# Loads of weight chunks in the last four chunk steps: one in flight instead of two

## The edit

In the paced range SyncE waits, before it issues a load, for the landing of the load just in front of it in the order, where it waited for that of the one before that. Order, buffers, sizes and all else stay.

```diff
             for at, n in enumerate(order):
                 b, before = raw_of[n], raw_after[n]
                 if at in paced:
-                    landed = order[at - 2]
+                    landed = order[at - 1]
                     sp.wait_ge(w_loaded[raw_of[landed]], 16 * raw_fills[landed])
                 if before is not None:
                     sp.wait_ge(*released(before))
```

## The program it belongs to

```python
for l in range(DEPTH):                                   # DEPTH = 1
    h = h + 0.5 * swiglu_ffn(rmsnorm(h, n1), w_gate1, w_up1, w_down1)      # D_FF = 2816
    h = h + hybrid_mixer(h, ...)
    h = h + 0.5 * swiglu_ffn(rmsnorm(h, n2), w_gate2, w_up2, w_down2)
return rmsnorm(h, final_norm_w)

# hybrid_mixer
proj = rmsnorm(h) @ w_in       # q, k, v, out-gate, beta, decay, gMLP u and v, gates A and B
y_a  = (rmsnorm(gated_delta_rule_chunked(q, k, v, ...)) * silu(g_out)) @ dn_w_o
y_b  = (gelu(u) * (W_s @ layernorm(gelu(v)) + b)) @ gm_w_o
out  = (sigmoid(gate_a) * y_a + sigmoid(gate_b) * y_b) @ w_out
```

## Baseline

| | |
|---|---|
| time, median of 3 runs | 1418.32 us (1402.69 to 1418.81) |
| time of the profiled execution | 1400.91 us |
| its span, slowest core (all cores 1391.4 to 1399.1) | 1399.1 us |
| PE busy | 1351.7 us (97%) |
| DVE busy / ACT busy / POOL busy | 757.0 / 552.7 / 139.9 us |
| chain of waits: PE / DVE / ACT / DMA | 87% / 6% / 2% / 2% |
| DMA busy share, mean rate over the span | queue of SyncE 37.1%, 120 GB/s |
| PE busy, 1100 to 1150 and 1150 to 1200 us | 48.69 and 47.94 of 50 us |
| DMA share, 1100 to 1150 and 1150 to 1200 us | 0.67 and 0.60 |

### One profiled run, no edit

One profiled execution on the slowest core, in us unless ns is written; L12 is line 12 of the kernel. 1 busy time (PEld: TensorE's weight loads), 2 busy tenths in 40 slices (PEclk: granted clock), 3 DMA queues, 4 the chain that ended last, 5 costly groups with the idle time before them and its releaser, 6 DMA issues.

```text
span 1399.1 us, 25266 instructions; the slowest of 8 cores (1391.4 to 1399.1 us)
## 1 busy us (share of the span) xinstructions
PE 1351.7 (97%) x10746; PEld 1065.0 (76%) x10746; DVE 757.0 (54%) x1249; ACT 552.7 (40%) x823; POOL 139.9 (10%) x174
## 2 busy tenths in 40 slices
PE   6999999999999999999999999999988999999997
PEld 4788888888877888887888788787777765654786
DVE  4543444344758774454454335556865543423897
ACT  4422223132456732322342233345552352232785
POOL 1000000000275200000000000113411011010000
PEclk9999999999999999999999999999999999999999
DMA  5333233332342122222222322222315766447895
GB/s 164 119 93 103 90 105 91 100 96 75 107 142 91 62 90 91 77 69 84 82 70 79 89 76 69 61 91 76 91 56 156 221 192 195 137 152 256 260 334 203
DMA packets 47344, 167.75 MB, mean 120 GB/s; under 512 B 5280, under 2 KB 5424, under 8 KB 47232
## 3 DMA queue, kind: packets, MB, share of 16 engines
q1 hardware_dynamic: 45792, 161.31, 37.1%
q0 software_dynamic: 1296, 4.56, 1.0%
q10 hardware_dynamic: 144, 0.26, 0.0%
HBM read 165.58 MB, written 0.52 MB: 119 GB/s over the span
## 4 chain that ended last, share of the span: by engine, by line
PE 87%; DVE 6%; ACT 2%; issue 2%; DMA 2%; SPq 0%; DVEq 0%; ACTq 0%
PE acc L1366 21%; PE acc L1368 20%; PE acc L1367 20%; PE acc L1415 8%; PE aux L1580 2%; PE aux L1570 2%; DVE w_lo L927 1%; PE acc L1386 1%; PE acc L1388 1%; PE acc L1387 1%; PE acc L1400 1%; DVE acc L1032 1%; PE aux L1622 1%; PE aux L1525 1%; DMA w_raw<-in_w_dn 1%
## 5 line engine op out<-in xcount | busy, mean ns | idle before, releaser
L629 ACT ACTIVATE w_hi<-w_raw 128x1024 fp32r<-128x1024 f32 (+1 forms) x236 | 245.1, 1041 | 564.9 <-PE acc L1368 548.4
L927 DVE TENSOR_TENSOR w_lo<-w_raw,w_hi 128x1024 fp32r<-128x1024 f32 (+1 forms) x202 | 240.4, 1201 | 53.5 <-ACT w_hi L629 53.0
L1366 PE MATMUL acc<-hh,w_hi 128*128 128x512 f32 (+1 forms) x664 | 266.8, 402 | 1.0 <-DVE dn_S L1163 1.0
L1366 PE MATMUL acc<-xh,w_hi 128*128 128x512 f32 (+1 forms) x648 | 258.7, 399 | 1.4 <-DVE w_lo L927 0.7
L1367 PE MATMUL acc<-hl,w_hi 128*128 128x512 f32 (+1 forms) x664 | 259.5, 391 | 0.0
L1368 PE MATMUL acc<-hh,w_lo 128*128 128x512 f32 (+1 forms) x664 | 259.2, 390 | 0.0
L1367 PE MATMUL acc<-xl,w_hi 128*128 128x512 f32 (+1 forms) x648 | 253.1, 391 | 0.0
L1368 PE MATMUL acc<-xh,w_lo 128*128 128x512 f32 (+1 forms) x648 | 253.0, 390 | 0.0
L1366 PEld LDWEIGHTS acc<-hh,w_hi 128*128 128x128 f32 (+1 forms) x664 | 124.7, 188 | 29.0 <-DVE dn_S L1163 1.4
L1368 PEld LDWEIGHTS acc<-hh,w_lo 128*128 128x128 f32 (+1 forms) x664 | 124.8, 188 | 27.2
L1367 PEld LDWEIGHTS acc<-hl,w_hi 128*128 128x128 f32 (+1 forms) x664 | 124.9, 188 | 26.1 <-issue 1.3
(11 more groups left out here) (290 smaller groups left out, 1586.0 us busy)
## 6 DMA issues: line engine op xcount, KB each, us to landing
w_raw<-in_w_gate SPq DMA_DIRECT2D x44, 512.0 KB, 3.7
w_raw<-in_w_up SPq DMA_DIRECT2D x44, 512.0 KB, 3.7
w_raw<-in_w_gu SPq DMA_DIRECT2D x44, 512.0 KB, 6.5
w_raw<-in_w_mix SPq DMA_DIRECT2D x40, 512.0 KB, 4.4
w_raw<-in_w_down SPq DMA_DIRECT2D x32, 512.0 KB, 3.7
w_raw<-in_w_dn SPq DMA_DIRECT2D x22, 512.0 KB, 11.6
w_raw<-in_w_k SPq DMA_DIRECT2D x16, 512.0 KB, 3.8
w_raw<-in_w_v SPq DMA_DIRECT2D x16, 512.0 KB, 3.7
```

Source lines behind the costliest of these rows:

```text
L629: A(his[b][:, 0:w], raws[r][:, 0:w], ACT.Copy).then_inc(w_hi_done, 1)
L927: TT(los[b][:, 0:w], raws[r][:, 0:w], his[b][:, 0:w].bitcast(f32), sub).then_inc(w_ready, 1)
L1366: MM(o, hi[:, k, :], a[:, k, part], start=(k == 0), stop=False)
```

## Expected

TensorE was taken to bound the kernel, with loads running ahead; serial loads would take over the path. Growth of 24 us to the last yb piece plus 3 us for the gu2 burst, on 1418, gave 1445 us, range 1418 to 1464.

## On the chip

Run time went up by 2.2%.

The changed kernel takes 1437.77 us (median of 4 runs, lowest 1436.20), the kernel before 1418.57 us (median of 4, 1402.69 to 1418.94). The ratio is 1.0223, 95% interval [1.0154, 1.0292]: slower; whether by more than 2% stays open, since the interval holds 1.02. Timed again on another chip the ratio was 1.0222 [1.0194, 1.0251]. The ratios leave out executions in which the cores of one die ran longer at a lower granted clock, such as one of 1483.67 us of the changed kernel (cores 0 to 3 at 0.94 to 0.96). The profiled executions lie further apart, 1400.91 and 1437.14 us; why is told under the point on the base.

What follows compares the result with a forecast made beforehand.

Steps and rivals of the forecast that it cites:

- this mechanism: Projections: one load in flight is slower than TensorE's use, about 3 us a load; the lead is eaten up, loads become the path.
- The duration of a serial load: Paced 512 KB loads: 3.4 to 3.7 us travelling alone, estimated at 3.7 us each with the wait and the issue.
- The start of the chain: SyncE's queue: the last q load is issued at 1066.8 us, set by buffers and unchanged, with 56 loads behind it.
- The growth up to the last yb piece: Projections: last yb load lands about 1282 us, its matmuls having begun near 1258 us; the path grows by 24 us.
- The part behind it: After the projections: eight gu2 loads, issued in a burst ahead of wo, may cost 3 us more.
- The base: Whole kernel: the growth of 27 us is added to 1418 us, giving 1445 us.
- The way out that did not come: Paced loads: at 3.4 us throughout they end at 1260.6 us, the lead covers nearly all, and the time is 1422 us.

## Afterwards

### Why the prediction was right, and where it was off

**The main cause.** With one load in flight, a piece of 512 KB arrives every 3.88 us (57 landings in 221.05 us, each issued 0.02 us after the one in front has landed). Before, TensorE's use called for one every 2.9 us: it took the 40 projection pieces in 140.6 us, and eight loads of ya, a later projection, stand between theirs (the forecast counted seven). The lead of the loads, the pieces landed before their use, was gone at the first wait, at 1129 us, and from then on the chain of landings set the end of the stretch: the last matmul of the branch projection yb started at 1293.1 instead of 1259.8 us. With each of the eight ya loads allowed to overlap the load in front, and all others one at a time, half of this came back (15.4 us late in place of 30.9, medians over cores). The forecast named this mechanism, and its range and direction held; several of its terms were off.

**The duration of a serial load.** Predicted: 3.4 to 3.7 us, 3.7 with wait and issue, plus 4 us in all for GpSimd's constant loads. Measured: median 3.6, mean 3.88 with everything; 57 of them took 221 us instead of the 215 of the estimate. The two slow ones beside the constant loads (5.81 and 6.24 us) cost 5 us above the median, about the 4 us foreseen; what was missing are eleven others of 4.2 to 5.0 us, 11 us above it. A chain adds up means, and a table of medians hides that tail. The Trainium skill, page "SBUF — State Buffer", section "The DMA setup-cost knee", gives a load a fixed part of about 2 us and bytes at 436 GB/s, which makes an estimate of 3.2 us for 512 KB. The 57 loads of the trace took 3.36 us and more, so all of them lie above that estimate.

**The start of the chain.** Predicted: the last q load goes out at 1066.8 us, which buffers set and which stays. This step failed: it went out at 1070.60 us. The q loads fall under the new wait too. The last four of them now go out one behind the other from 1059.2 us, at 3.6 to 4.2 us each, where before all four were issued between 1060.5 and 1066.8 us. These 4 us and the 6 us of the point above put the landing of the last yb load at 1291.7 in place of the forecast 1282 us.

**The growth up to the last yb piece** was forecast as 24 us and is 33.3 us on the slowest core, 30.9 us by the medians of all cores. The difference on the slowest core is the two points above; by the medians it is 7 us.

**The part behind it.** Predicted: 3 us for the burst of eight gu2 loads ahead of those of wo. Measured: from the last yb matmul to the end it is 142.2 us against 139.3, 2.9 us more (3.0 by the medians of all cores); the matmuls of wo wait 5.8 us for loads, where before they waited for none. This term was right.

**The base.** The sum was put on 1418 us, the median of before, and so came to 1445 for a measured 1437.8 although its growth of 27 us was too small (31 us by the ratio, 36 between the profiled executions). That it came out within 8 us is partly luck: on the 1401 us of the profiled execution the same growth gives 1428. On another chip the kernel before ran 25 times: most runs were near 1399 to 1404 us, but in the four at 1417 to 1418 us two neighbouring cores (spans 1413.6 to 1416.2) had a mean granted clock of 0.972 to 0.975 while the other six stayed at 0.99 and ended below 1399 us. The three runs of before near 1418 us were most likely of that kind; their cores were not recorded, so this stays open. In the changed kernel a run with two cores at 0.971 and 0.973 showed them at 1432.1 and 1424.7 us, no later than the others (1426.5 to 1434.4). A slower TensorE costs less where loads hold it back: with only the first 32 loads serial, two cores with matmuls of 698 ns instead of 592 started their last yb matmul 12 and 14 us behind the median of the six others, and with all loads serial but the ya loads 2 and 3 us. The medians lie 19 us apart, the profiled executions 36, and the ratio of 1.022 (31 us on 1401) in between. That the medians understate it is shown by the second timing (31.4 us).

**The way out that did not come.** The forecast also named how there could be no slowdown: had every load taken 3.4 us, the lead would have covered nearly all, by its own estimate. The mean was 3.88 us. But a lead that covers serial loads is real: with the second 32 loads alone serial, they took 3.85 us each (123.35 us for 32 on the slowest core) and the kernel lost 0.1% [-0.25%, 0.43%].

### What to carry to other kernels

A limit on transfers in flight costs nothing while loads lead, and the full difference of rates once the lead is gone: compare the time of one serial transfer, as a mean over its stretch, with the time in which the consumer uses one, and then count the buffered lead. A lead is one reserve for the whole stretch, so the costs of a change's parts do not add up: with one load in flight for the first 32 loads alone this kernel lost 8 us, for the last 32 alone 1 us, and for all 64 31 us. Loads that nobody waits for yet still lengthen the chain when they are issued one at a time: here, letting 8 of 64 overlap gave half of the loss back. And a share of the chain of waits is not a cost: DMA had 11% of it in the kernel that lost 0.1%, and 19% in the one that lost 2.2%.

### What the runs showed of the hardware that was not expected

Two of the four cores of a die can run at a lower granted clock for a long stretch while the other six cores of the chip keep theirs. With one load in flight for the first 32 loads alone, core 5 and core 0 of one and the same execution, windows of 50 us (busy times of PE, PEld, DVE, ACT and POOL, granted clock, DMA share, GB/s), core 5 first:

```profile
1050.00:1100.00 50.00, 46.05 (x660) 42.19 (x661) 26.79 (x77) 14.05 (x34) 5.03 (x15) 0.78 0.45 138
1100.00:1150.00 50.00, 49.59 (x736) 27.92 (x735) 16.06 (x48) 18.90 (x33) 4.17 (x12) 0.81 0.46 139
1150.00:1200.00 50.00, 48.94 (x744) 31.13 (x744) 24.31 (x63) 12.04 (x25) 4.53 (x12) 0.81 0.68 214
```

```profile
1050.00:1100.00 50.00, 46.75 (x682) 41.58 (x673) 29.58 (x86) 15.72 (x36) 5.07 (x15) 0.93 0.45 139
1100.00:1150.00 50.00, 47.26 (x762) 28.13 (x761) 18.30 (x51) 21.45 (x41) 4.20 (x12) 0.97 0.50 149
1150.00:1200.00 50.00, 44.64 (x762) 27.48 (x761) 18.63 (x54) 13.94 (x26) 4.56 (x12) 1.00 0.66 197
```

At 0.81 TensorE is busy for 49 to 50 of 50 us and waits for no load: the projections' matmuls (line 1415) take 698 ns in the median there, 592 on core 0, and the core ends at 1417.7 us where core 0 ends at 1402.7. The Trainium skill, page "TensorE: Matmul & The Clock Gate", section "Part 1: The HAM clock gate", tells of a peak-current limiter that takes a whole die to 13/16 of the clock, which is 0.81 of 2.4 GHz and neither of the levels 1.2 and 2.4 GHz. The 0.81 agrees; here it held two cores of a die (4 and 5) while the other two of that die had a mean of 0.99 over the span, so in this case it did not take the whole die. Who reads such a run as the change's effect would have put 15 us on it.
